# Three mixer layers on one core: attention heads of layers 2 and 3 interleaved with projections, and the vector chains rewritten

## The chip, the cores and the metric

The kernel runs on one core of one Trainium2 chip. The metric is device microseconds (us) of one execution on that core; three executions of the kernel before are given, and one further execution was profiled. The engines are named as the profile names them: PE multiplies matrices (PEld loads its stationary operand), DVE is the vector engine, ACT the activation engine, POOL is GpSimd, SP issues the DMAs. Matrix products write PSUM, which has eight banks of 128 x 512 numbers; everything else stands in SBUF.

## The reference, cut to what matters

256 tokens of width 1024 pass through a network in fp32. Layer 1 is a latent attention (8 heads) with a gated convolutional feed-forward net, layer 2 a differential attention (8 heads, two score maps each) with another such net, layer 3 a hybrid of two attentions of 8 heads each (one over a causal mask, one over the 64 best keys that an indexer picks), two sigmoid gates, and a mixture of 32 experts. The parts that the change touches:

```python
# layer 1: scores of a head, and rotation of part of queries and keys
sc = (qn @ k_nope + qr @ k_rope) * scale ; p = softmax(sc) ; o = p @ v ; out = o @ w_o
apply_rope(x): concat([x1*cos - x2*sin, x1*sin + x2*cos])
# layer 2: two maps j for each head, a distance penalty, and a difference of two softmaxes
sc = q_j @ k_j * scale - slope * dist ; p = softmax(sc)
a = p[0] - lam * p[1] ; o = a @ v
o = rms_norm(o, subln_g) * (1 - lam_init) ; out = o @ w_o
# layer 3: q, k rotated; moba = softmax over causal mask; dsa = softmax over the mask of the top 64 scores
mixed = sigmoid(ga) * (o_a @ w_proj_a) + sigmoid(gb) * (o_b @ w_proj_b)
x = x + mixed @ w_out ; x = x + hier_moe(rms_norm(x))
# rms_norm: x * rsqrt(mean(x*x) + eps) * gain
```

## The kernel before, in words

Every weight matrix is streamed in pieces of at most 128 x 2048 numbers. For each piece SP issues two DMAs into `raw` (a ring of 4, `load`), ACT copies it rounded into `high` (`high_of`, L1123), POOL subtracts to get `low` (`lows`, L552), and PE makes three products for each tile, high by high, low by high and high by low (`product`, L590 to L592). A piece's place in `high` comes free when PE has used it (`pieces_used`). The order of the pieces is fixed in `W`, and all five engines walk through it in their own hand-written program; the banks that a group of products uses are dealt out by `plan()`, either in turn or by a list of bank numbers.

`attention` exists once for each of PE, DVE and ACT, and runs over steps s with the heads staggered. In step s PE makes the scores of head s (L689), then whatever `beside(s)` holds, then the transposes of the probabilities of head s-2 (L702), then the product with the values of head s-3 (L714 or L721). DVE adds the bias to the scores of head s (L1609), takes the largest of each row (L1613), multiplies it by minus the scale (L1614), and, for head s-1, takes reciprocals of the sums (L1625) and scales the probabilities (L1630 and L1635 with two maps, L1637 with one). ACT makes the exponentials (L1210), with the sums as an accumulated output, and moves the transposed probabilities out of the bank (L1160).

Layer 1 is already interleaved: `mla_beside` puts the next heads' projections, and then the output projection, among the steps of its attention. In layer 2 the order is: 8 pieces of queries and keys, attention with all 4 pieces of values in step 1, a wait for all 8 heads, the normalisation of the heads (`refined` over 16 sums, two multiplications L1768), transposes, and the 4 pieces of the output projection. In layer 3 it is: projections and rotations (`rope`, two products and an addition, L1579 to L1587, in SBUF), attention `moba_att` with gate a in step 1, gate b, during which DVE picks the top keys (L1821 to L1827), attention `dsa_att` with the projection of branch a in step 1, the projection of branch b, then the sum of both (L1851, `mixed_ready`), its transposes and the last projection. After it come a router and the experts: `four_pairs` on SP streams the experts' weights into eight slots, the first of which waits for `mixed_ready`; PE works through 16 pairs of experts.

`refined(dst, src, width, n)` improves ACT's reciprocal root by one Newton step, with four DVE instructions on 128 x n numbers (L1479 to L1484), the last three each behind the one before.

## Time and profile before

| | |
|---|---|
| median of 3 executions | 1425.67 us (1424.09 to 1430.08) |
| the profiled execution | 1426.64 us, of which 1424.8 us are the span of its instructions |
| PE busy | 1331.2 us (93%) |
| DVE, ACT, POOL busy | 557.5, 545.0, 570.0 us |
| granted PE clock, mean | 0.978 of full speed |

The profile's span runs from the first to the last instruction. Layer 1's mixer takes it up to about 129 us, the first feed-forward net to 319, layer 2's mixer from 332.3 (its first product) to 471.3, the second net to 668, layer 3's mixer from 680 to 932, the router to 957, the experts to 1413. A group of equal instructions is shown with its count, its busy time and what ended the idle time of its engine before it; in the view of waits, the time is that of the engine on the left.

### The profile page before, as it was taken

The numbers are of one execution on the slowest core, as the hardware profiler recorded it, in microseconds if no ns is written. First come the engines' busy times: TensorE is split into PE (matmuls) and PEld (weight loads), VectorE is DVE, ScalarE is ACT, GpSimd is POOL, SyncE is SP. The second block draws the span as 40 slices with busy tenths as digits, with TensorE's granted clock in tenths as the row PEclk, the third lists the DMA queues.
The fourth block names the chain that finished last, engine by engine and source line by source line (L and its number), as shares of the span: only waits on it lengthen the run. The fifth ranks groups of instructions, "written<-read, shape, count | busy, mean of one in ns | idle before, by whom it ended". The sixth has DMA issues, their size and how long they took to land.

```text
span 1424.8 us, 19820 instructions
## 1 busy us (share of the span) xinstructions
PE 1331.2 (93%) x7721; PEld 970.8 (68%) x7721; DVE 557.5 (39%) x1199; ACT 545.0 (38%) x850; POOL 570.0 (40%) x132
## 2 busy tenths in 40 slices
PE   6999999999977899999999897889999999999996
PEld 5767999998856799998888574674454454444442
DVE  4543444443264444445456487241121111112112
ACT  4553655555455455555454645211111111111112
POOL 5532888885642398787568552300000000000000
PEclk9999999999998999999999998989999999999999
DMA  7631665654531286664345421568999999999995
GB/s 265 211 89 59 198 187 187 197 200 156 177 118 30 71 245 188 188 196 155 132 165 179 146 89 59 222 250 341 423 422 423 422 423 422 423 423 423 423 423 229
DMA packets 164259, 341.20 MB, mean 239 GB/s; under 512 B 11001, under 2 KB 113754, under 8 KB 139610
## 3 DMA queue, kind: packets, MB, share of 16 engines
q1 hardware_dynamic: 164186, 340.18, 64.5%
q8 instruction: 51, 0.84, 0.2%
q14 instruction: 22, 0.18, 0.0%
HBM read 339.10 MB, written 1.05 MB: 239 GB/s over the span
## 4 chain that ended last, share of the span: by engine, by line
PE 78%; DVE 9%; DMA 7%; ACT 2%; SPq 2%; issue 1%; POOL 1%; ACTq 0%; DVEq 0%
PE bank L590 16%; PE bank L592 16%; PE bank L591 16%; PE bank L1054 12%; DMA ring<-in_w 6%; PE bank L1078 6%; PE bank L1005 4%; PE bank L689 2%; SPq L525 2%; PE bank L600 1%; PE bank L1035 1%; PE bank L721 1%; DVE att L1613 1%; DVE room L1609 1%; DVE xn L1637 1%
## 5 line engine op out<-in xcount | busy, mean ns | idle before, releaser
L552 POOL TENSOR_TENSOR low<-raw,high 128x2048 fp32r<-128x2048 f32 (+4 forms) x128 | 569.8, 4479 | 349.0 <-ACT high L1123 349.0
L590 PE MATMUL bank<-xh,high 128*128 128x256 f32 x872 | 243.6, 279 | 6.4 <-POOL low L552 4.1
L1123 ACT ACTIVATE high<-raw 128x2048 fp32r<-128x2048 f32 (+4 forms) x128 | 234.8, 1847 | 26.5 <-PE bank L590 18.4
L591 PE MATMUL bank<-xl,high 128*128 128x256 f32 x872 | 242.7, 278 | 0.0
L592 PE MATMUL bank<-xh,low 128*128 128x256 f32 x872 | 242.6, 278 | 0.0
L1054 PE MATMUL bank<-ring,room 128*64 128x512 f32 x768 | 228.3, 595 | 6.4 <-DMA ring<-in_w 4.8
L590 PEld LDWEIGHTS bank<-xh,high 128*128 128x128 f32 x872 | 163.8, 188 | 9.4 <-POOL low L552 4.5
L592 PEld LDWEIGHTS bank<-xh,low 128*128 128x128 f32 x872 | 165.1, 189 | 0.0
L591 PEld LDWEIGHTS bank<-xl,high 128*128 128x128 f32 x872 | 163.8, 188 | 0.7
L590 PE MATMUL bank<-high,xh 128*128 128x512 f32 (+4 forms) x400 | 153.9, 385 | 10.4 <-DVE xl L1502 4.8
L592 PE MATMUL bank<-high,xl 128*128 128x512 f32 (+4 forms) x400 | 151.3, 378 | 0.0
L591 PE MATMUL bank<-low,xh 128*128 128x512 f32 (+4 forms) x400 | 150.6, 376 | 0.0
L1054 PEld LDWEIGHTS bank<-ring,room 128*64 128x64 f32 x768 | 71.3, 137 | 113.8 <-issue 113.8
L1078 PE MATMUL bank<-ring,room 128*64 128x512 f32 x384 | 113.5, 595 | 0.7 <-ACT room L1440 0.7
L590 PEld LDWEIGHTS bank<-high,xh 128*128 128x128 f32 x400 | 76.4, 191 | 27.2 <-issue 8.2
L592 PEld LDWEIGHTS bank<-high,xl 128*128 128x128 f32 x400 | 76.1, 190 | 14.5
L591 PEld LDWEIGHTS bank<-low,xh 128*128 128x128 f32 x400 | 76.3, 191 | 13.5
L1440 ACT ACTIVATE room<-bank 128x512 f32<-128x512 f32 x16 | 9.6, 598 | 193.7 <-PE bank L1065 193.7
L591 PE MATMUL bank<-low,hh 128*128 128x512 f32 x192 | 75.4, 393 | 0.0
L592 PE MATMUL bank<-high,hl 128*128 128x512 f32 x192 | 75.2, 392 | 0.0
L590 PE MATMUL bank<-high,hh 128*128 128x512 f32 x192 | 75.2, 391 | 0.0
L1296 ACT ACTIVATE room<-bank,room 128x256 f32<-128x256 f32 x64 | 32.7, 562 | 107.4 <-PE bank L592 106.8
(208 smaller groups left out, 1821.2 us busy)
## 6 DMA issues: line engine op xcount, KB each, us to landing
ring<-in_w SPq DMA_DIRECT2D x144, 1024.0 KB, 24.3
raw<-in_ffn_w_up SPq DMA_DIRECT2D x88, 512.0 KB, 4.9
room<-in_w SPq DMA_DIRECT2D x24, 1024.0 KB, 21.1
xspare<-in_w SPq DMA_DIRECT2D x24, 1024.0 KB, 26.0
raw<-in_ffn_w_down SPq DMA_DIRECT2D x44, 512.0 KB, 3.9
raw<-in_w_in SPq DMA_DIRECT2D x44, 512.0 KB, 4.2
raw<-in_diff_w_qkv SPq DMA_DIRECT2D x24, 512.0 KB, 4.6
raw<-in_mla_w_o SPq DMA_DIRECT2D x8, 512.0 KB, 5.1
```

What stands on the lines that cost most here:

```text
L525: sp.dma_start(halves[c][a].unsqueeze(1), w[:, bass.ds(8 * i + (2 * j + e), 1), a * HALF:a * HALF + HALF]).then_inc(arrived[c][a], 16)
L552: pool.tensor_tensor(low[:, p % PARTS, 0:n], raw[:, p % RING, 0:n], high[:, p % PARTS, 0:n], ALU.subtract).then_inc(low_ready, 1)
L590: first = pe.matmul(out_, a[0], b[0], start=start, stop=False)
L591: pe.matmul(out_, a[0], b[1], start=False, stop=False)
L592: return first, pe.matmul(out_, a[1], b[0], start=False, stop=stop)
L600: ins = pe.transpose(b[0:cols, at:at + rows], src, ident[0:rows, 0:rows])
L689: ins = pe.matmul(b[:, t * S:t * S + S], qs[n][:, t * P:t * P + P], ks[n], start=n == 0, stop=n == len(qs) - 1)
L1005: ins = pe.matmul(bank[2 + k // 4][:, P * (k % 4):P * (k % 4) + P], xn[:, t, P * k:P * k + P], Sel[:, t].rearrange("p e c -> p (e c)"), st ...
L1054: ins = pe.matmul(bank[x][CAP * e:CAP * e + CAP, :], XgT[:, k, CAP * e:CAP * e + CAP], rows_of(j, x, e, k, EF), start=k == 0, stop=k == KT ...
L1078: ins = pe.matmul(bank[1 + hf][CAP * e:CAP * e + CAP, :], hidT[:, k, CAP * e:CAP * e + CAP], rows_of(j, 2, e, k, D)[:, 512 * hf:512 * hf + ...
L1123: act.activation(high[:, p % PARTS, 0:n], raw[:, p % RING, 0:n], ACT.Copy).then_inc(high_ready, 1)
L1296: act.activation(fbuf[b][a], bank[b][:, a * S:a * S + S], ACT.Identity, bias=par(3, a), scale=par(1, a)).then_inc(centre, 1)
```

## The change

Three things are done. **Layers 2 and 3 are interleaved as layer 1 was.** In layer 2 five pieces of queries and keys (of eight) come ahead of the attention; the other three and the four pieces of values lie one in each of steps 0 to 6, and the output projection is cut into four pieces, of which each is made as soon as two heads are normalised: in steps 8 and 10, and two behind the loop. The normalisation is done for two heads at a time (`outputs_scaled`, DVE steps 5, 7, 9, 11), straight from the bank. In layer 3 the two attentions become one of 16 heads; the values of branch b and the two gates lie in steps 0 to 9, one piece each, projection a in steps 10 and 12, projection b in step 16 and behind the loop; the picking of the top keys is spread over DVE's steps 0 to 7. **The scores are made negative or subtracted the other way**, so that DVE's smallest value of each row goes to ACT as it is and the multiplication L1614 is gone; the exponentials take `scale=-1`, and scale factors move into copies. In layer 2 the exponentials of the second map stay in the bank of their scores (`held`) until DVE adds them. **DVE's forms change:** the probabilities are scaled by `tensor_scalar` with an accumulated output that nothing reads; `refined` and the factors of the second map work on single numbers (128 x 1); `rope` multiplies in place in the bank and adds from the bank. Semaphores `down_ready` and `roped` give way to the banks' own.

```diff
+QKV = ["q0", "k0", "q1", "k1", "q2", "v0", "k2", "v1", "q3", "v2", "k3", "v3"]
...
+    def diff_beside(s):
+        if s in (6, 8, 10):
+            groups(f"diff_t{s // 2 - 3}", 1, [2])
+        if s in (0, 4):
+            groups(f"diff_v{s // 4}", 2, [4, 5])
+        elif s in (1, 3, 5):
+            groups(f"diff_q{s}", 1, [6])
+        elif s == 8:
+            groups("diff_o", 4, [4, 5, 6, 7])
+
+    attention("diff_att", diff_beside, ([0, 1, 7], 2, 3), paired=True)
...
+    attention("hyb_att", hyb_beside, ([0, 1], 2, 3))
...
+            def diff_beside(s):
+                if s in (6, 8, 10):
+                    outputs_transposed(s // 2 - 3)
+                if s in (0, 2, 4, 6):
+                    by_token(G[f"diff_v{s // 4}"], W["qkv"] + 5 + s, X, [4], [512], k_from=2 * (s % 4), k_all=KT)
+                elif s in (1, 3, 5):
+                    two_heads(G[f"diff_q{s}"], W["qkv"] + 5 + s)
+                elif s in (8, 10):
+                    moved(pe, G[f"diff_t{s // 2 - 4}"])
+                    square_out("diff_o", W["diff_wo"], X, s // 2 - 4, 1)
...
+            moved(pe, G["diff_t2"])
+            square_out("diff_o", W["diff_wo"], X, 2, 1)
+            outputs_transposed(3)
+            moved(pe, G["diff_t3"])
+            square_out("diff_o", W["diff_wo"], X, 3, 1)
...
+            def hyb_beside(s):
+                if s < 2:
+                    by_token(G["vb"], W["vb"] + s, X, [4], [512], k_from=4 * s, k_all=KT)
+                    if s == 0:
+                        rotated("kb")
+                elif s < 10:
+                    name = ("ga0", "ga1", "gb0", "gb1")[s // 2 - 1]
+                    by_token(G[name], W["vb"] + s, X, [4], [512], k_from=4 * (s % 2), k_all=KT)
+                elif s in (10, 12):
+                    projected("a", s // 2 - 5)
+                elif s == 16:
+                    projected("b", 0)
...
# ACT
             def head_out(g, hd, b):
...
+                if hd % 2:
+                    full(act, g)
+                    for x in range(4):
+                        at = 2 * (hd - 1) + x
+                        squares(ss_o[:, at:at + 1], b[:, P * x:P * x + P], score[:, x // 2, P * (x % 2):P * (x % 2) + P],
+                                pair_squares)
+                    act.wait_ge(pair_squares, 2 * (hd + 1))
+                    guess(rs_o[:, 2 * hd - 2:2 * hd + 2], ss_o[:, 2 * hd - 2:2 * hd + 2], P)
...
# DVE
             def refined(dst, src, width=D, n=2):
 
-                v2, a = st[:, 32:32 + n], st[:, 48:48 + n]
-                dve.tensor_scalar(v2, src, -0.5 / width, -0.5 * EPS, ALU.mult, ALU.add)
+                v2, a = ([st[:, at + x:at + x + 1] for x in range(n)] for at in (32, 48))
+                y = [dst[:, x:x + 1] for x in range(n)]
+                for x in range(n):
+                    ins = dve.tensor_scalar(v2[x], src[:, x:x + 1], -0.5 / width, -0.5 * EPS, ALU.mult, ALU.add)
+                link(ins)
                 guesses[0] += 1
                 dve.wait_ge(guessed, guesses[0])
-                link(dve.tensor_tensor(a, dst, dst, ALU.mult))
-                link(dve.tensor_tensor(a, a, v2, ALU.mult))
-                link(dve.scalar_tensor_tensor(dst, a, 1.5, dst, ALU.add, ALU.mult))
+                for x in range(n):
+                    ins = dve.tensor_scalar(a[x], y[x], y[x], v2[x], ALU.mult, ALU.mult)
+                link(ins)
+                for x in range(n):
+                    ins = dve.tensor_scalar(y[x], a[x], 1.5, y[x], ALU.add, ALU.mult)
+                link(ins)
...
+                link(dve.scalar_tensor_tensor(xr, xr, scale, cb, ALU.mult, ALU.mult))
+                a, b = x, swapped[:, 0:nh * HD]
...
+                dve.tensor_tensor(dst, a, b, ALU.add).then_inc(bank_moved[BANK[g]], 1)
...
-                            link(dve.tensor_reduce(att[:, 0, c, j, :], src, AX, ALU.max))
-                        dve.tensor_scalar(att[:, 1, c, 0:maps, :], att[:, 0, c, 0:maps, :], -scale, None,
-                                          ALU.mult).then_inc(neg_max, 1)
+                            ins = dve.tensor_reduce(att[:, 1, c, j, :], src, AX, ALU.min)
+                        ins.then_inc(neg_max, 1)
...
                         for t in range(NT):
                             p0, r0 = prob(hd, 0, maps, t), att[:, 3, c, 0, t:t + 1]
...
+                            ins = dve.tensor_scalar(p0, p0, r0, None, ALU.mult, ALU.add, accum_out=att[:, 0, c, 0, t:t + 1])
+                        if maps == 2:
+                            for t in range(NT):
+                                r1 = att[:, 3, c, 1, t:t + 1]
+                                ins = dve.tensor_scalar(r1, r1, st[:, 14:15], None, ALU.mult)
+                            link(ins)
+                            g = sc[hd, 1]
+                            for t in range(NT):
+                                p0 = prob(hd, 0, maps, t)
+                                ins = dve.scalar_tensor_tensor(p0, bank[BANK[g]][:, t * S:t * S + S], att[:, 3, c, 1, t:t + 1],
+                                                               p0, ALU.mult, ALU.add)
+                            ins.then_inc(bank_moved[BANK[g]], 1)
+                            moved(dve, g)
+                            ins = dve.tensor_copy(att[:, 0, c, 1, 0:1], att[:, 0, c, 0, 0:1])
                         ins.then_inc(probs, 1)
...
+            def outputs_scaled(m):
+                dve.wait_ge(pair_squares, 4 * m + 4)
+                r = rs_o[:, 4 * m:4 * m + 4]
+                refined(r, ss_o[:, 4 * m:4 * m + 4], P, 4)
+                g = A_["diff_att"][2][2 * m]
+                full(dve, g)
+                dve.tensor_tensor(otok[:, :, S * m:S * m + S].rearrange("p t (j d) -> p j t d", d=P),
+                                  bank[BANK[g]][:, :].rearrange("p (j t d) -> p j t d", j=2, t=NT),
+                                  spread(r3(r, b=NT), 2, NT, P), ALU.mult).then_inc(bank_moved[BANK[g]], 1)
                 moved(dve, g)
+                dve.tensor_copy(st[:, 27:28], r[:, 0:1]).then_inc(o_ready, 1)
```

## Rows read from the trace of the kernel before

**Rows 1.** The page: GB/s that the DMAs moved, in 40 slices.

```profile
GB/s 265 211 89 59 198 187 187 197 200 156 177 118 30 71 245 188 188 196 155 132 165 179 146 89 59 222 250 341 423 422 423 422 423 422 423 423 423 423 423 229
```

**Rows 2.** Chain that ended last, near its end: start us, us, what.

```profile
1368.95 29.54 DMA ring<-in_w
```

**Rows 3.** Windows: busy us (xcount) of PE, PEld, DVE, ACT, POOL; clock, DMA share, GB/s.

```profile
332.30:376.10 43.80, 43.77 (x384) 43.57 (x384) 2.04 (x7) 20.18 (x18) 36.69 (x8) 1.00 0.63 212
379.00:401.20 22.20, 22.20 (x97) 17.91 (x96) 8.75 (x15) 11.13 (x22) 15.22 (x4) 1.00 0.28 100
401.20:442.50 41.30, 25.90 (x145) 21.21 (x145) 32.01 (x73) 26.89 (x101) 7.20 (x2) 0.79 0.27 74
762.80:904.40 141.60, 125.22 (x542) 90.15 (x541) 94.70 (x179) 73.70 (x131) 64.88 (x14) 0.93 0.28 97
798.00:825.60 27.60, 20.85 (x89) 11.83 (x88) 20.80 (x46) 17.03 (x42) 5.60 (x2) 0.88 0.25 88
825.60:847.80 22.20, 22.20 (x97) 17.95 (x96) 21.24 (x52) 9.25 (x8) 12.96 (x3) 1.00 0.25 87
860.10:893.10 33.00, 23.37 (x90) 12.92 (x89) 23.53 (x48) 17.11 (x44) 8.56 (x2) 0.79 0.10 32
```

**Rows 4.** Waits of PE, 376 to 475 us: us in total, times, longest.

```profile
PE bank L702 <- DVE xn L1635: 13.3, 6, 5.5
```

**Rows 5.** Waits of PE, 775 to 906 us.

```profile
PE bank L702 <- DVE xn L1637: 14.9, 8, 6.3
```

**Rows 6.** Timeline of layer 2's attention: start us, us, instructions [idle before <-releaser].

```profile
403.76 1.14 PE L689 MATMUL bank<-room 64*128 64x256 f32 x8
...
406.13 2.29 DVE L1614 TENSOR_SCALAR att<-att 128x4 f32<-128x4 f32 x1
...
410.39 1.12 PE L702 MATMUL bank<-cs,xn 128*128 128x128 f32 x4 [5.48 <-DVE xn L1635]
...
413.67 0.62 DVE L1630 TENSOR_SCALAR xn<-xn,att 128x256 f32<-128x256 f32 x2
413.75 0.19 ACT L1210 ACTIVATION_READ_ACCUMULATOR xn<-room,att 128x1 f32 x1
...
414.33 0.88 DVE L1635 SCALAR_TENSOR_TENSOR xn<-xn,att 128x256 f32<-128x256 f32 x2
...
415.12 0.68 DVE L1609 SCALAR_TENSOR_TENSOR room<-cs,bank 128x512 f32<-128x512 f32 x1
...
415.84 0.69 DVE L1613 TENSOR_REDUCE att<-room 128x2 f32<-128x512 f32 x1
415.94 1.16 PE L714 MATMUL bank<-room 128*128 128x128 f32 x8
```

**Rows 7.** Timeline, DVE beside POOL: start us, us.

```profile
380.33 0.69 DVE L1613 TENSOR_REDUCE att<-room 128x2 f32<-128x512 f32 x1
381.05 2.18 DVE L1614 TENSOR_SCALAR att<-att 128x4 f32<-128x4 f32 x1
...
800.78 4.50 POOL L552 TENSOR_TENSOR low<-raw,high 128x2048 fp32r<-128x2048 f32 x1 [1.68 <-ACT high L1123]
800.80 0.16 DVE L1625 RECIPROCAL att<-att 128x2 f32<-128x2 f32 x1
800.99 4.44 DVE L1637 TENSOR_SCALAR xn<-xn,att 128x256 f32<-128x256 f32 x1
```

**Rows 8.** Timeline of PE in layer 3's first attention, one head without a wait.

```profile
817.25 1.13 PE L689 MATMUL bank<-room 64*128 64x256 f32 x4
818.34 0.66 PE L702 MATMUL bank<-cs,xn 128*128 128x128 f32 x4
818.93 1.08 PE L721 MATMUL bank<-room 128*64 128x256 f32 x4
```

**Rows 9.** Timeline of ACT: the load of a function table.

```profile
785.25 1.28 ACT L1160 ACT_TABLE_LOAD   x1
```

**Rows 10.** Chain that ended last, in layer 1's entry: start us, us, what.

```profile
30.08 2.60 DVE st L1483
```

More of the change, by code:

```diff
@@ L125, in attention @@
                 for j in range(maps):
-                    sc[s, j] = one(banks and banks[0][(s + j) % len(banks[0])])
+                    sc[s, j] = one(banks and banks[0][(maps * s + j) % len(banks[0])])
             beside(s)
@@ L474, in _ @@
             ffn(0, behind0)
[L475 to L479 removed]
+            for x, name in enumerate(QKV):
+                n = int(name[1])
+                if name[0] == "v":
+                    piece = (4 * (n % 2), 4, 2048 + 512 * (n // 2), 512)
+                else:
+                    piece = (0, 8, 1024 * (name[0] == "k") + 256 * n, 256)
+                weights(W["qkv"] + x, A["diff_w_qkv"][0], [piece])
+                if x == 4:
+                    pre_gains(3, A["norm_g"][1, 2])
+                    post_gains(2, A["norm_g"][1, 1])
             square(W["diff_wo"], A["diff_w_o"][0])
@@ L1196, in _, with attention @@
             heads_done = [0]
-            def attention(name, scale, biased, output, between=None):
+            def attention(name, biased, output, between=None):
                 heads, maps = STAGES[name]
@@ L1216, in attention @@
                                     ins.then_inc(bank_moved[BANK[sc[s, 0]]], 1)
-                    if between:
+                    if between and maps == 1:
                         between(s)
-                    if s == heads and name != "moba_att":
+                    if s == heads and name in ("mla_att", "hyb_att"):
                         load_table(ACT.Abs_reciprocal_sqrt)
-                    if 2 <= s < heads + 2:
+                    if maps == 1 and 2 <= s < heads + 2:
                         g = tr[s - 2]
@@ L1791, in rotate @@
                     full(dve, G[last + "_t"] + t)
[L1792 removed]
+                    rope(G[name] + t, t, 8, rr[:, t, :])
             rotate("qa", "ki")
@@ L1826, in _ @@
-            link(dve.tensor_scalar(selm, work[0], -2e38, -NEG, ALU.is_le, ALU.mult))
-            link(dve.scalar_tensor_tensor(selm, selm, NEG, caus, ALU.add, ALU.add))
-            def gate_a():
-                for g in range(G["ga"], G["ga"] + 4):
-                    moved(dve, g)
-                for t in range(NT):
-                    for hf in range(2):
-                        g = G["pa"] + 2 * t + hf
-                        full(dve, g)
-                        x = siga[:, t, 512 * hf:512 * hf + 512]
-                        dve.tensor_tensor(x, bank[BANK[g]][:, :], x, ALU.mult).then_inc(bank_moved[BANK[g]], 1)
@@ L1839, in _, with output, hyb_beside @@
-            attention("dsa_att", HD_SCALE, lambda s: (selm, 1.0), output(xl, xh), gate_a)
-            for g in range(G["gb"], G["gb"] + 4):
-                moved(dve, g)
+            def output(g, hd, b):
+                at = 64 * (hd % 2)
+                low_, high_ = ((hl, hh), (xl, xh))[hd // 8]
+                low_part(g, low_[at:at + 64, hd % 8 // 2, :], high_[at:at + 64, hd % 8 // 2, :], b[at:at + 64, 0:S])
+            def hyb_beside(s):
+                if s < TOPK // 8:
+                    for t in range(NT):
+                        ins = dve.max(top8[:, t, :], work[s % 2][:, t, :])
+                    link(ins)
+                    for t in range(NT):
+                        ins = dve.match_replace(work[1 - s % 2][:, t, :], top8[:, t, :], work[s % 2][:, t, :], -3e38)
+                    link(ins)
+                if s == 7:
+                    link(dve.tensor_scalar(selm, work[0], -2e38, -NEG, ALU.is_le, ALU.mult))
+                    link(dve.scalar_tensor_tensor(selm, selm, NEG, caus, ALU.add, ALU.add))
+                if s == 13:
+                    for n in range(2):
+                        for t in range(NT):
+                            moved(dve, G[f"ga{n}"] + t)
+                    for t in range(NT):
+                        for hf in range(2):
+                            g = G["pa"] + 2 * t + hf
+                            full(dve, g)
+                            x = siga[:, t, 512 * hf:512 * hf + 512]
+                            dve.tensor_tensor(x, bank[BANK[g]][:, :], x, ALU.mult).then_inc(bank_moved[BANK[g]], 1)
@@ L1842, in _ @@
+            moved(dve, G["kb"] + 1)
+            attention("hyb_att", lambda s: (selm if s >= 8 else caus, -1.0), output, hyb_beside)
+            for n in range(2):
+                for t in range(NT):
+                    moved(dve, G[f"gb{n}"] + t)
             for t in range(NT):
```

346 lines of the change are left out of this document (161 added, 185 removed).

## The prediction, made before the kernel was run

> **What bounds the kernel now.** I began with the page: PE is busy for 93% of the span, the other engines for 40% or less. The slices of GB/s then show two regimes [rows 1]: up to the 27th of 40 slices the rate follows what PE asks for, behind that it stands at 422 to 423, the stream of the experts' weights at its limit. In the chain of waits its longest DMA link near the end is 29.54 us [rows 2]. So the last third goes by that stream, and nothing in the experts can get faster. But the stream has a starting point: its first slots wait for `mixed_ready`, at the end of layer 3's mixer, as PE's own work on router and experts does. Whatever the three mixers save moves stream and PE earlier by the same time. The question is therefore how much PE time the mixers lose.
>
> The windows show that [rows 3]. In the dense stretches (332.3 to 376.1, 379 to 401.2, 825.6 to 847.8) PE is busy to the last hundredth at clock 1.00. In the three attentions behind them it isn't: 25.90 of 41.30 us at clock 0.79, 20.85 of 27.60 at 0.88, 23.37 of 33.00 at 0.79. The views of waits name the reason: PE's transposes L702 wait for DVE's probabilities, 13.3 us in layer 2, 14.9 us in layer 3 [rows 4, 5]. The timeline shows the price of each: 5.48 us without work, and then the same four transposes take 1.12 us [rows 6] where they take 0.66 beside steady work [rows 8]: the lower of PE's two levels, 1.2 for 2.4 GHz.
>
> Why is DVE late? In one head of layer 2, L1614 works on 4 numbers per partition and takes 2.29 us [rows 6]. It also takes 2.18 us behind a reduce over 512 numbers that took 0.69; in layer 3 L1637 takes 4.44 us, as long as the piece of POOL (4.50) that began 0.2 us ahead of it, while the reciprocal between the two took 0.16 [rows 7]. The same form took 0.62 us for two of 256 numbers where POOL was still by L1630 [rows 6]. So `tensor_scalar` from SBUF to SBUF waits for POOL's piece; reduce, reciprocal and forms that read a bank don't.
>
> **Layer 2.** The stage runs from 332.3 to 471.3, 139.0 us. What PE must do in it: 8 pieces of queries and keys, 43.8; 8 pieces of values and of the output projection at 22.20 / 4 = 5.55, 44.4 [rows 3]; 8 heads of 1.14 + 0.66 + 1.16, some overlapped, 2.9 each, 23.2 [rows 6, 8]; 16 output transposes as four groups of 0.66, 2.6. Sum 114.0, so 25.0 us are lost now: 15.4 as idle time in the attention [rows 3], the rest in the normalisation behind it, the slow clock and between stages.
>
> The weave puts one piece beside each of steps 0 to 6. A step of PE is then 5.5 + 2.9 = 8.4 us. What DVE needs for a step afterwards: per map 0.68 + 0.69, so 2.7; reciprocals 0.2; two accumulating `tensor_scalar`; two on single numbers and a copy, each near the reciprocal's 0.16, so 0.5; two of 0.44 from the bank, 0.9 [rows 6, 7]. No row has the accumulating form. Its lower bound is L1630's 0.31; its upper one, where it doesn't wait, 0.69 (the reduce over 512, which also adds up, twice as wide); where it waits, 4.44 [rows 7]. I take 0.31 + 0.19, as ACT pays 0.19 to read its accumulator [rows 6], so 1.0 for two. Together 5.5 us with the gaps, under 8.4: PE no longer waits in these steps. L1614 goes from the chain altogether.
>
> The Trainium skill, "SBUF — State Buffer", section "Who interferes with whom", says that `tensor_scalar` can take the pair of ports that GpSimd uses, but not in the form that also writes out its accumulator. The rows on L1614 and L1637 agree with its first half [rows 7]; none shows its second.
>
> What PE still waits for. Step 7 has nothing beside: PE needs 2.9 us, DVE 2.7 for the last scores, 2.6 for the probabilities, and then `outputs_scaled` (12 instructions on single numbers, 1.8, and a product over 512, 0.7): 9.2 with gaps, including 1.1 from PE's scores to the first of it. The transposes of step 8 therefore wait 6.2 us. In step 10 they wait for ACT's four squares (1.8, an estimate: a read of 0.19 and as much work as a third of an exponential's), a table load of 1.28 [rows 9], the guess, 0.3, and DVE's 2.5, less PE's 1.9 of other work: 3.9. Behind the loop the last transposes wait for 2.0. The pause of 6 us costs clock as the one before did (0.5 us per 1.1 us of work until it returns, 1.2 in all), and 0.3 for the rest. That leaves 13.6 of the 25.0: **a gain of 11.4**. Bounds: 8 left (table load and squares hidden, clock kept), 17; or 20 with the first rival.
>
> **Layer 3.** From 762.8 to 904.4, 141.6 us [rows 3]. Must: 14 pieces at 5.55, 77.7; 16 heads of 2.76 (from 817.25 to the next start, [rows 8]), 44.2; the transposes of `kb`, 1.0. Sum 122.9, lost 18.7. The weave gives ten steps a piece, and some later ones a projection: 8.3 us for PE. DVE needs 0.68 + 0.69 + 0.2 + 1.0, and an eighth of the picking, 21.24 / 8 = 2.7 at most [rows 3]: 5.2, and a low part. It fits. POOL makes one piece of 4.5 us per step and fits. ACT has the eight changes between sigmoid and exponential, 1.28 each [rows 9], hidden under steps of 8.3. The mask `selm` keeps two forms that wait for POOL, up to 9 us in step 7; its probabilities are wanted in PE's step 9, 4.7 us later than that allows: hidden. What stays: steps 13 to 15, where gate a puts four products of 0.7 on DVE between heads, 4; the end of the loop, 2. **Gain 12.7**; bounds 3 and 11 left.
>
> **Layer 1 and the rest.** In the entry's chain `refined` has an instruction of 2.60 us on a few numbers [rows 10]; three stand in a row, and most of their time lies beside keys and values. I take 1.3 for them and for L1614's disappearance; bounds 0 and 2.6. `refined` has 6 instructions of about 0.16 for 4 elsewhere, nothing. The rotation in the bank lies under dense products, nothing; if the bank then came free too late it would cost up to 0.7 (a product over 512) per piece, four of them. Three pieces of queries and keys and four of values change their place in SP's queue only by order: the ring of 4 is refilled as PE frees places, and a piece per 8.4 us is less than the 5.5 of now, so SP and its DMAs aren't late. The two waits on banks in place of `down_ready` and `roped` come with the addition that the old ones came with: nothing.
>
> Sum: 11.4 + 12.7 + 1.3 = 25.4, from the profiled 1424.8 of span to 1399.4; the execution around it adds 1.8, the median shown is 1.0 lower than that, 1425.67, so **1400**.
>
> **The rivals.** *Single numbers still wait for POOL.* `refined`, the factors of the second map and the copies ahead of `probs` are such forms, and no row has one of 128x1 beside POOL; the nearest is L1614 on 4 numbers, which waits [rows 7]. Against it speaks only that the reciprocal doesn't, which is another operation. A wait is between 0 and 4.5 us, on the mean half of it in the half of the time that POOL works; two places per step bring DVE from 5.5 to about 9 us in layer 2, over PE's 8.4, and one in each `outputs_scaled`. It loses 6 to 8: 1407. By the Trainium skill, "VectorE: DVE Perf Modes", section "What auto-detection actually checks", a single-source form qualifies where the outermost dimensions that aren't 1 are both even or equal; whether a single number is such a case it leaves open.
>
> *Fewer stalls than I left.* If step 8 and step 10 find their outputs ready, most of 13.6 + 6 goes: between 1381 (all) and 1392.
>
> *The weave gives back what it gains.* Heads two steps apart, banks dealt out by hand (three for two maps of scores, one held until DVE's addition) and ACT's longer steps can each make PE wait by 1 us per step; over 18 steps this leaves 1413 to 1425.
>
> *Slower: DVE becomes the bound.* If the accumulating form takes the port as L1637 does, every step pays one piece of POOL: 5.5 + 4.6 and 1.3 for the single numbers behind it, 11.4 for 8.4 in layer 2 over eight steps, +24; 5.2 + 4.6 = 9.8 for 8.4 over ten in layer 3, +14. From 1400 that is **1438**. It decides from a DVE step of about 10 us; below that the old losses outweigh it. For it: before, L1637 waited for the whole piece with the same operands. Against: the reduce, which adds up, didn't.
>
> **How the numbers follow.** My forecast 0.60, single numbers 0.18, fewer stalls 0.09, gain given back 0.08, slower 0.05. The forecast's own bounds (8 to 17 and 3 to 11 left, 0 to 2.6) add to 1390 to 1410; with the single numbers' case and half of the weave's the range is **1389 to 1415**, with the far ends of three rivals outside. What a measurement can tell from no change is about 0.5%, 7 us: faster means under 1418.5. That holds for the forecast, the first two rivals and half of the third: 0.90; the same 0.06; slower 0.04.
>
> **What would show it.** PE's waits on probabilities gone from steps 0 to 6; in layer 2 one of about 6 us and one of 4 at the output transposes. The accumulating `tensor_scalar` at 0.5 with its read, whether POOL works or not; forms on single numbers at 0.15 beside POOL. Clock 1.00 in both attentions but for the end of layer 2's. Stages of about 127.5 us (layer 2) and 129 (layer 3); feed-forward nets and the experts' stage as long as before. Wrong if a form on DVE still takes 2 to 4.5 us beside POOL in a step, if PE waits at L689 for a bank or a score, or if the experts' stage grows by what the mixers saved.

## The result, and the profile after

The changed kernel takes 1415.76 us (median of five, 1414.73 to 1416.78), the kernel before beside it 1427.53 us (five, 1424.09 to 1430.82): a ratio of 0.9921, 95% interval 0.9906 to 0.9935. The gain is 11.8 us where 25.4 were predicted; the time lies 0.8 us outside the predicted range. The profiled execution has a span of 1415.0 us against 1424.8.

The two interleaved stages first, as windows: length, then busy time (and count) of PE, PEld, DVE, ACT, POOL, granted clock, DMA share, GB/s. The kernel before, layer 2 from its first product to the end of its last projection, and layer 3 from its first interleaved piece to the end of its last projection:

```profile
332.30:471.17 138.87, 119.33 (x757) 104.91 (x757) 51.11 (x108) 70.81 (x156) 73.40 (x16) 0.94 0.39 128
762.81:904.15 141.34, 124.96 (x539) 89.90 (x538) 94.54 (x178) 73.69 (x131) 64.88 (x14) 0.93 0.28 97
```

The same stages of the changed kernel, two stretches inside the first, and the second cut in two:

```profile
332.76:465.55 132.79, 117.86 (x753) 103.80 (x754) 56.15 (x182) 74.59 (x154) 73.41 (x16) 0.94 0.45 143
425.50:430.73 5.23, 5.23 (x19) 4.68 (x19) 3.04 (x12) 2.29 (x2) 0.00 (x0) 0.51 0.00 0
441.55:447.66 6.11, 6.11 (x21) 5.34 (x21) 0.79 (x2) 2.49 (x2) 0.61 (x1) 0.50 0.01 3
757.50:847.04 89.54, 88.40 (x389) 65.88 (x389) 49.60 (x137) 60.61 (x96) 53.94 (x12) 1.00 0.42 141
847.04:895.30 48.26, 39.17 (x150) 26.50 (x150) 22.02 (x57) 17.53 (x39) 9.94 (x3) 0.86 0.07 22
757.50:895.30 137.80, 127.56 (x538) 92.38 (x538) 71.62 (x194) 78.13 (x135) 63.88 (x14) 0.95 0.30 99
```

Layer 2 has become 6.1 us shorter (11.4 predicted), layer 3 only 3.5 (12.7 predicted). Steps 0 to 10 of layer 3, which all have a piece and end at 847.04, run as predicted: PE busy for 88.40 of 89.54 us at clock 1.00. Nearly everything is lost in the last 48 us, where most steps have no piece and the clock is 0.86.

The waits of PE in the two stages (us in total, times, longest) answer to [rows 4, 5]:

```profile
PE bank L749 <- DVE room L1849: 13.4, 3, 7.1
PE bank L624 <- DVE xl L1582: 1.6, 1, 1.6
...
PE bank L757 <- DVE xl L1580: 6.5, 5, 2.6
PE bank L757 <- DVE hl L1580: 1.5, 1, 1.5
PE bank L624 <- DVE room L1669: 1.1, 1, 1.1
PE bank L624 <- DVE xl L1580: 1.1, 1, 1.1
```

The waits for probabilities are gone. In their place stand waits of the value products (L749 in layer 2, L757 in layer 3) for their output bank: in layer 2 until the pair before is normalised (L1849), in layer 3 until DVE has taken the low part of the head before (L1580). The plan gives both attentions one bank for outputs, number 3. In these two layers the kernel before dealt all eight in turn.

What follows such a wait is seen in PE's timeline: eight value products behind the 7.09 us, and the same eight where PE came from a piece.

```profile
425.50 2.05 PE L749 MATMUL bank<-room 128*128 128x128 f32 x8 [7.09 <-DVE room L1849]
...
435.29 1.06 PE L749 MATMUL bank<-room 128*128 128x128 f32 x8
```

2.05 us for 1.06: the lower of the two levels, and by the windows it stayed for 5.23 us of work here and 6.11 us behind the wait of 4.68 in step 9 (clock 0.51 and 0.50).

DVE's forms did what was predicted. Two accumulating multiplications beside a piece of POOL (DVE and POOL in the timeline):

```profile
412.18 0.48 DVE L1710 TENSOR_SCALAR_CACHE_REDUCE xn<-xn,att 128x256 f32<-128x256 f32 x1
...
412.50 4.61 POOL L586 TENSOR_TENSOR low<-raw,high 128x2048 fp32r<-128x2048 f32 x1 [3.40 <-ACT high L1183]
...
412.59 0.08 DVE L1710 DVE_READ_ACCUMULATOR xn<-xn,att 128x1 f32 x1
412.59 0.47 DVE L1710 TENSOR_SCALAR_CACHE_REDUCE xn<-xn,att 128x256 f32<-128x256 f32 x1
...
412.99 0.33 DVE L1714 TENSOR_SCALAR att<-att,st 128x1 f32<-128x1 f32 x2
```

The second one begins 0.09 us behind the start of the piece and takes 0.47 us, where L1637 took 4.44 [rows 7]; two instructions on single numbers take 0.33 us together while the piece still runs.

### The profile page after: what moved, and what is told of

It reads as the page before. It is cut to its first block, busy times and chain, and to the rows that moved or that the text cites. A ratio compares the mean times of both kernels' runs of the same rounds, so it can differ in the third digit from the quotient of the medians.

```text
span 1415.0 us, 19947 instructions
## 1 busy us (share of the span) xinstructions
PE 1330.8 (94%) x7717; PEld 970.4 (69%) x7717; DVE 518.4 (37%) x1323; ACT 553.7 (39%) x852; POOL 567.4 (40%) x132
## 4 chain that ended last, share of the span: by engine, by line
PE 81%; DMA 7%; DVE 6%; ACT 2%; SPq 2%; issue 1%; POOL 1%; ACTq 0%; DVEq 0%
PE bank L624 16%; PE bank L626 16%; PE bank L625 16%; PE bank L1114 12%; PE bank L1138 6%; DMA ring<-in_w 6%; PE bank L1065 3%; PE bank L723 3%; SPq L559 2%; PE bank L757 2%; PE bank L634 2%; PE bank L1095 1%; POOL low L586 1%; PE bank L653 1%; PE bank L749 1%
## 5 line engine op out<-in xcount | busy, mean ns | idle before, releaser
L624 PE MATMUL bank<-high,xh 128*128 128x512 f32 (+4 forms) x400 | 158.2, 395 | 10.5 <-DVE xl L1580 4.7
L625 PE MATMUL bank<-low,xh 128*128 128x512 f32 (+4 forms) x400 | 153.5, 384 | 0.0
L1114 PEld LDWEIGHTS bank<-ring,room 128*64 128x64 f32 x768 | 71.5, 137 | 113.8 <-issue 113.8
L1220 ACT ACTIVATE room<-bank 128x512 f32<-128x512 f32 (+2 forms) x74 | 41.0, 575 | 93.4 <-PE bank L634 36.6
```

Of the source, the lines that this page charges most:

```text
L624: first = pe.matmul(out_, a[0], b[0], start=start, stop=False)
L625: pe.matmul(out_, a[0], b[1], start=False, stop=False)
L1114: ins = pe.matmul(bank[x][CAP * e:CAP * e + CAP, :], XgT[:, k, CAP * e:CAP * e + CAP], rows_of(j, x, e, k, EF), start=k == 0, stop=k == KT ...
L1220: act.activation(dst, src, func, scale=scale).then_inc(bank_moved[BANK[g]], 1)
```

## The experiments

Three questions were open: whether the fall of the clock costs what the windows suggest, whether the one output bank is what makes layer 3's steps wait, and which half of the change, the forms or the interleaving, brought the gain. All times below stand beside runs of the kernel before on the same chip (medians 1427.50 to 1427.76 us).

### The changed kernel again

> The changed kernel once more, on the chip of the runs beside it. In its first profile TensorE's products of 128x256 came every 113.6 ns in the second feed-forward net and every 118 ns in layer 2, in the kernel before it was the other way round, which is worth 2 to 5 us and has no part of the change behind it. If that spacing belongs to the program, it comes out the same here; if it is drawn anew in each execution, it changes places. Time 1414 to 1417 us in either case.

It took 1413.99 us (1412.12 to 1415.86; ratio 0.9897, 0.9872 to 0.9921). Its two stages, against which the edits are held:

```profile
332.75:463.12 130.37, 115.44 (x753) 101.74 (x753) 56.16 (x182) 74.63 (x154) 73.36 (x16) 0.95 0.45 145
753.90:891.68 137.78, 127.55 (x538) 92.02 (x538) 71.63 (x194) 78.19 (x135) 63.92 (x14) 0.95 0.29 99
```

The 240 products of 128x256 ahead of layer 2's attention came every 113.8 ns this time (from one start to the next), against 118.1 ns in the first profile: 27.4 for 28.4 us. So this spacing is drawn anew in each execution. The other 1.4 us of the 2.4 that layer 2 is shorter lie behind the wait in step 7: the same 149 products take 38.68 us to the end of the stage at a mean clock of 0.87, where they took 40.05 at 0.85. How long the clock stays low behind the same wait is not the same in each execution either. A difference of 2 us in a layer, or of some 4 us in a single execution, thus has no part of a change behind it. Stages are therefore compared below, and the whole time only by its medians.

### Products that nothing reads in the waits

```diff
+                        if name == "diff_att" and s in (7, 9):
+                            moved(pe, G["diff_t0"])
+                            keep_clock(*((26, bank[6]) if s == 7 else (17, bank[0])))
+                        if name == "hyb_att" and s in (14, 15, 18):
+                            keep_clock(10 if s == 14 else 4, bank[(s + 1) % 2], hl)
                         if by_tokens:
...
+            keep_clock(4, bank[0], hl)
             projected("b", 1)
```

> The changed kernel with products that nothing reads (512 columns, 0.23 us each) in TensorE's waits for the output bank: 26 and 17 of them in steps 7 and 9 of layer 2, 10, 4 and 4 in steps 14, 15 and 18 of layer 3, 4 behind its loop. All waits end when they did before. My theory: behind these waits the same work took 5.3 us longer in layer 2 and some 6 us in layer 3, because the granted clock fell to half; with the dummies it stays up, and the time falls by 8 to 11 us, to 1404 to 1408. Rival one: the clock falls for a reason of its own, or comes back as late: no gain, and the clock of those stretches as low. Rival two: the dummies run past the end of the waits and cost what they give: within 2 us of the changed kernel.

1406.95 us (1405.44 to 1408.32; ratio 0.9845, 0.9821 to 0.9868), 7.0 us less than the run beside it; a little under the 8 to 11 expected. The windows of layer 2, of the work behind step 7's wait, and of layer 3:

```profile
334.22:461.52 127.30, 122.35 (x795) 107.04 (x796) 56.08 (x182) 74.62 (x154) 73.39 (x16) 1.00 0.46 149
426.86:433.00 6.14, 6.14 (x33) 5.31 (x34) 3.04 (x12) 2.49 (x2) 1.94 (x1) 1.00 0.00 0
751.88:884.88 133.00, 127.26 (x559) 92.56 (x559) 71.63 (x194) 78.18 (x135) 63.95 (x14) 1.00 0.31 103
```

```profile
426.86 1.16 PE L754 MATMUL bank<-room 128*128 128x128 f32 x8 [1.09 <-DVE room L1855]
```

The clock is 1.00 in both stages, the eight value products behind the wait take 1.16 us for 2.05, and the stages are 3.1 and 4.8 us shorter than in the repetition (130.37, 137.78), though DVE's and ACT's work is the same (71.63 and 78.18 us busy in layer 3, as before the edit). Only PE does more, and its wait in step 7 ends 92.6 us into the stage as it did (92.7). Layer 2 had the slow spacing here (118.1 ns); against the first profile, which had it too, it is 5.5 us shorter. The stretches at half speed there give 5.23 × 0.49 + 6.11 × 0.50 = 5.6 us. So the price of the low clock is shown, and not argued.

### Low parts ahead of the scores in layer 3

```diff
                 for s in range(heads + 4):
+                    if s >= 4 and output and name == "hyb_att":
+                        output(ou[s - 4], s - 4, bank[BANK[ou[s - 4]]])
                     if s < heads:
...
-                    if s >= 4 and output:
+                    if s >= 4 and output and name != "hyb_att":
```

> The changed kernel, with VectorE in layer 3 subtracting the low part of a head's output ahead of the next head's scores and not behind them. My theory: in the steps of layer 3 without a piece TensorE's value product waits for the single output bank, which VectorE frees only behind the bias and the minimum of scores that TensorE itself has just made, so each such step is a chain of both engines (waits of 1.47, 1.47, 2.58 and 1.01 us); with the order turned these waits shrink by about 1.4 us each, and with them the fall of the clock behind the longest: 5 to 8 us faster than the changed kernel, 1407 to 1411. Rival: VectorE's length of a step is what counts, not the order in it: the scores come later by what the low part takes, and the time stays within 2 us.

The chain that this cuts, in the changed kernel's timeline of DVE and PE at step 11, which has no piece: bias, minimum, low part, and then the value product that had to wait for it.

```profile
847.15 0.69 DVE L1689 SCALAR_TENSOR_TENSOR room<-prow,bank 128x512 f32<-128x512 f32 x1 [5.47 <-PE bank L723]
847.87 0.69 DVE L1696 TENSOR_REDUCE att<-room 128x2 f32<-128x512 f32 x1
848.59 0.43 DVE L1580 TENSOR_TENSOR hl<-bank,hh 64x256 fp32r<-64x256 f32 x1
...
849.16 1.05 PE L757 MATMUL bank<-room 128*64 128x256 f32 x4 [1.47 <-DVE hl L1580]
```

With the order turned, layer 3's window and its two longest sums of waits:

```profile
759.94:891.43 131.49, 124.20 (x537) 89.87 (x537) 71.36 (x194) 77.97 (x135) 63.83 (x14) 0.97 0.31 104
```

```profile
PE bank L757 <- DVE xl L1580: 2.8, 3, 1.3
PE bank L736 <- ACT room L1220: 2.2, 2, 1.5
```

137.78 has become 131.49 us, 6.3 less, inside the expected 5 to 8. The waits for the bank fell from 8.0 to 2.8 us; 2.2 came back as waits for ACT's copy (L1220), so that all waits of PE fell from 10.2 to 7.2 us. The other half of the gain is the clock, 0.97 for 0.95. The median of the whole time doesn't show it (1413.76, 1410.03 to 1416.25, against 1413.99), and with four executions the time alone would have given the verdict to the rival. The profiled execution, the longest of the four, lost the gain elsewhere against the repetition's profile: 4.2 us in its first feed-forward net, which had the slow spacing (last section), 1.1 in layer 2, 1.2 between the two windows, and 2.0 between layer 3's window and the 24 filling products ahead of the router (44.9 us for 42.9). The others left no profile, so why the median did not move stays open. The stage decides here. In the time, the three edits together (below) are 6.2 us faster than the piece in step 7 alone, with layer 3 5.1 and layer 2 1.5 us shorter.

### The forms alone, in the order of before

```diff
                         dve.tensor_scalar(att[:, 1, c, 0:maps, :], att[:, 0, c, 0:maps, :], -scale, None,
-                                          ALU.mult).then_inc(neg_max, 1)
+                                          ALU.mult, ALU.add, accum_out=junk[:, 0, c, 0:1]).then_inc(neg_max, 1)
...
-                                ins = dve.tensor_scalar(p0, p0, r0, None, ALU.mult)
+                                ins = dve.tensor_scalar(p0, p0, r0, None, ALU.mult, ALU.add, accum_out=junk[:, 2, c, t:t + 1])
```

and likewise the two multiplications of the second map.

> The kernel before, order and all, with one part of the change alone: its tensor_scalar instructions on probabilities, on the factors of the second map and on the largest values also write out an accumulator, so that they don't wait for GpSimd's piece. My theory: of the waits of before three were waits for a piece (5.48, 4.86 and 6.27 us, each the first behind a dense stretch); they shrink by about 4 us each and the clock falls less: 10 to 15 us faster than before, 1410 to 1417, so that the forms alone bring about as much as the whole change and the interleaving nothing that is left. Rival: the waits were TensorE's work running out in an attention with nothing beside it; then the forms alone bring 3 us or less and the interleaving brought the rest.

1419.07 us (1414.80 to 1423.58; ratio 0.9939, 0.9917 to 0.9961): 8.5 us faster than before, neither 10 to 15 nor 3. The two stages, and PE's waits in them:

```profile
331.55:470.84 139.29, 119.86 (x757) 104.84 (x757) 49.56 (x140) 70.92 (x156) 73.47 (x16) 0.93 0.40 127
759.56:893.73 134.17, 125.60 (x539) 90.09 (x538) 82.21 (x226) 73.34 (x131) 65.11 (x14) 0.95 0.31 102
```

```profile
PE bank L703 <- DVE xn L1637: 13.1, 6, 4.1
...
PE bank L703 <- DVE xn L1639: 6.7, 10, 1.4
```

Layer 3 is 7.2 us shorter, more than the whole change gives it, with no interleaving at all: its waits fell from 14.9 [rows 5] to 6.7 us. Layer 2 gained nothing: its waits are 13.1 us, as good as before [rows 4]. The first fell from 5.5 to 4.1, and the others took it back: they are DVE's own work, which was busy for 24.51 of the 25.74 us between the first and the last of these waits' ends. A head takes 5.15 us there for 4.87 before, since two multiplications with an accumulator take longer than the 0.62 us of the plain ones.

### The interleaving without the accumulating form

```diff
-                            ins = dve.tensor_scalar(p0, p0, r0, None, ALU.mult, ALU.add, accum_out=att[:, 0, c, 0, t:t + 1])
+                            ins = dve.tensor_scalar(p0, p0, r0, None, ALU.mult)
...
-                            ins = dve.tensor_copy(att[:, 0, c, 1, 0:1], att[:, 0, c, 0, 0:1])
+                            ins = dve.tensor_copy(att[:, 0, c, 1, 0:1], att[:, 3, c, 0, 0:1])
```

> The changed kernel, interleaved as it is, with one part undone: the probabilities are scaled by tensor_scalar without the accumulator, as before. My theory: the form decides; beside a piece of GpSimd (4.5 us) each head then pays up to 4 us on VectorE, whose steps grow from 5.5 to about 9.5 us against TensorE's 8.3, in layer 3 for some eight heads and in layer 2 for some six: 10 to 20 us slower than the changed kernel, 1424 to 1434, so that the interleaving without the form is worth nothing or costs. Rival: beside a piece of its own TensorE has enough to do and hides the wait: within 3 us of the changed kernel.

1422.85 us (ten executions, 1414.38 to 1424.93; ratio 0.9958, 0.9940 to 0.9976), 8.9 us slower than the changed kernel's repetition and still 4.9 faster than before. Its stages, then two rows of its timeline and one of its waits in layer 2:

```profile
332.74:471.44 138.70, 119.49 (x753) 104.99 (x753) 66.83 (x166) 75.33 (x154) 73.72 (x16) 0.93 0.42 136
763.40:901.01 137.61, 127.65 (x537) 92.43 (x537) 78.66 (x162) 78.09 (x135) 64.26 (x14) 0.95 0.29 99
```

```profile
371.29 4.59 POOL L586 TENSOR_TENSOR low<-raw,high 128x2048 fp32r<-128x2048 f32 x1 [2.15 <-ACT high L1183]
...
372.51 3.79 DVE L1710 TENSOR_SCALAR xn<-xn,att 128x256 f32<-128x256 f32 x2
```

```profile
PE bank L723 <- DVE xn L1719: 4.8, 3, 2.2
```

The form waits for POOL again (3.79 us for two where the accumulating pair took 0.95), and layer 2 falls back to 138.70 us, the length of before. Layer 3 does not: 137.61 against 137.78 us; the view of its waits has none for probabilities, since there DVE's wait lies under a piece of PE. My theory holds for one stage and the rival for the other. The four kernels together:

| stage, us | order of before | interleaved |
|---|---|---|
| layer 2, forms that wait | 138.9 | 138.7 |
| layer 2, accumulating forms | 139.3 | 130.4 and 132.8 |
| layer 3, forms that wait | 141.3 | 137.6 |
| layer 3, accumulating forms | 134.2 | 137.8 |

In layer 2 neither half does anything without the other that single profiles can show. In layer 3 either half helps, and the interleaving, as it was written, costs 3.6 us on top of the forms.

### The normalisation ahead of the probabilities

In step 7 of layer 2 DVE calls `beside(s)`, which normalises, ahead of the block that scales the probabilities, and not behind it.

> The changed kernel, with VectorE in step 7 of layer 2 normalising the pair of heads ahead of the probabilities of head 6 and not behind them. My theory: TensorE's longest wait (7.09 us in step 7, for the one bank of outputs) ends with that normalisation, so it shrinks by the 2.3 us of the probabilities, to about 4.6, and the fall of the clock behind it is no longer: 2 to 3 us less in layer 2. Rival: the normalisation itself waits for ScalarE's table load and root, which end only then: no gain in the wait, and the probabilities later by 2.6 us.

```profile
334.32:464.27 129.95, 116.98 (x753) 103.18 (x753) 56.07 (x182) 74.58 (x154) 73.41 (x16) 0.95 0.45 146
```

```profile
PE bank L749 <- DVE room L1851: 11.4, 3, 5.1
```

The wait is 5.13 us for 7.09, and layer 2 took 129.95 us; the first profile of the changed kernel, with the same spacing of products (118.1 ns), has 132.79. The 2.8 us agree with the expectation: 2.0 are the wait, and the rest is no more than what the clock changed between two executions of one kernel. The time doesn't show them (1416.56, 1413.72 to 1419.02; ratio 0.9911, 0.9883 to 0.9940). It stays at one profile.

### A piece in step 7

```diff
-QKV = ["q0", "k0", "q1", "k1", "q2", "v0", "k2", "v1", "q3", "v2", "k3", "v3"]
+QKV = ["q0", "k0", "q1", "k1", "v0", "v1", "q2", "k2", "q3", "k3", "v2", "v3"]
...
-                if s in (0, 2, 4, 6):
-                    by_token(G[f"diff_v{s // 4}"], W["qkv"] + 5 + s, X, [4], [512], k_from=2 * (s % 4), k_all=KT)
-                elif s in (1, 3, 5):
+                if s in (0, 1, 6, 7):
+                    by_token(G[f"diff_v{s // 4}"], W["qkv"] + 4 + s, X, [4], [512], k_from=4 * (s % 2), k_all=KT)
+                elif s in (2, 3, 4, 5):
```

> The changed kernel with four pieces ahead of layer 2's attention and eight in it, so that step 7 has one too (values of heads 4 to 7 in steps 6 and 7, the transposes of the first pair a step later). My theory: the 7.09 us in step 7 were TensorE with nothing to do; the piece of 5.6 us fills them, the wait falls to about 1.5 us, and the clock stays up behind it: 6 to 8 us faster in layer 2 than the changed kernel, near 1407. Rival: the wait reappears at the next place that needs the same normalisation or the same probabilities (step 8), and the gain is under 3 us.

1409.85 us (1405.43 to 1411.52; ratio 0.9875, 0.9850 to 0.9900). Layer 2, and its waits:

```profile
332.88:457.41 124.53, 114.23 (x752) 100.77 (x753) 56.16 (x182) 74.37 (x154) 73.25 (x16) 0.99 0.47 152
```

```profile
PE bank L749 <- DVE room L1852: 7.8, 3, 4.7
```

5.8 and 8.3 us less than in the two profiles of the changed kernel (8.3 with the same slow spacing); the sum of waits falls from 13.4 to 7.8 us, and the clock of the stage is 0.99. The piece fills the wait, and it doesn't come back at step 8.

### Three edits together

The piece in step 7, the low parts first, and 17 products that nothing reads in step 9 of layer 2.

> Three edits together: the piece in step 7, the low parts ahead of the scores in layer 3, and 17 products that nothing reads in the wait of step 9 of layer 2. If the stages are independent, as my theory has it, the gains add: 6 to 8 in layer 2, 2 for the clock behind step 9, 6.3 in layer 3 (which the profile of that edit alone showed between the first product beside and the transposes of the sum): 14 to 16 us faster than the changed kernel, 1398 to 1402. Rival: the experts' stream, and not TensorE, sets the end once the mixers are this short: then the experts' stage grows by what the mixers save and the time stays at 1407.

1403.65 us (1402.31 to 1405.55; ratio 0.9832, 0.9806 to 0.9858):

```profile
335.12:458.15 123.03, 116.71 (x769) 102.47 (x770) 56.18 (x182) 74.36 (x154) 73.29 (x16) 1.00 0.48 154
746.87:879.55 132.68, 126.14 (x538) 91.09 (x537) 71.34 (x194) 77.98 (x135) 63.86 (x14) 0.96 0.30 103
```

10.3 us less than the repetition, where 14 to 16 were expected; in the stages 7.3 and 5.1, with layer 2 in the slow spacing (118.2 ns) here and in the fast one in the repetition. The rival is out: from the 24 filling products ahead of the router to the end it is 478.1 us here (922.45 to 1400.5), 478.1 in the changed kernel (936.9 to 1415.0) and 478.7 in the kernel before (946.04 to 1424.8). What a mixer saves arrives at the end.

### The two causes that the prediction had left out, alone

Dummies (products that nothing reads) in steps 7 and 9 of layer 2, and the low parts first in layer 3, with the pieces where the change put them.

> The changed kernel with only the two edits that remove what my prediction had left out: products that nothing reads in the waits of steps 7 and 9 of layer 2 (26 and 17, against the fall of the clock), and in layer 3 the low parts ahead of the scores. Where the pieces lie is unchanged. If the fall of the clock and the chain through the one output bank are where the predicted gain went, they add: about 4 us in layer 2 (of the 7 us that dummies in both layers gave) and 6.3 in layer 3, to 1403 to 1406, near the 1400 that was predicted. Rival: the two overlap, since each run alone removed the same low clock; then 1407, as with the dummies in both layers.

1405.55 us (five, 1403.90 to 1407.06; ratio 0.9846, 0.9822 to 0.9870), inside the expected 1403 to 1406:

```profile
332.18:459.46 127.28, 122.34 (x795) 107.04 (x796) 56.05 (x182) 74.55 (x154) 73.32 (x16) 1.00 0.47 149
752.18:883.88 131.70, 123.34 (x538) 89.61 (x538) 71.36 (x194) 77.98 (x135) 63.85 (x14) 0.99 0.31 104
```

The two edits add, to the same lengths as alone (127.30 and 131.49), though the time alone, with 1407 inside its spread, would not rule out the rival.

### A faster version

The three edits, and in layer 3 dummies (6, 2, 4 and 4 in steps 14, 15, 18 and behind the loop) and other banks for the values of branch b.

```diff
-            groups("vb", 2, [4, 5])
-            groups("kb_t", 2, [6, 7])
+            groups("vb", 2, [6, 7])
+            groups("kb_t", 2, [4, 5])
```

> The three edits of the last run (piece in step 7, low parts first, dummies in step 9), and two more in layer 3: 6, 2, 4 and 4 products that nothing reads in steps 14, 15 and 18 and behind the loop, and values of branch b in banks 6 and 7 instead of 4 and 5, where the rotation of the last keys still holds its banks when the first piece begins (a wait of 1.15 us). Expected: that wait gone, clock of layer 3's last 25 us at 1.00: 2 to 4 us faster than that run, 1400 to 1402. Rival: the dummies keep the clock but lengthen the waits by as much: 1403 to 1404.

1401.88 us (five, 1398.94 to 1405.23; ratio 0.9827, 0.9803 to 0.9851), faster than both kernels; against the three edits it is 1.8 us by the medians, within both spreads. Layer 2 is as with the three edits (123.10 us). The wait of 1.15 us in step 0 of layer 3 is gone, and the clock of its last 25 us is 0.93 where the three edits had 0.83, not 1.00 as expected:

```profile
746.14:877.23 131.09, 127.36 (x553) 92.32 (x553) 71.36 (x194) 77.81 (x135) 63.93 (x14) 0.99 0.30 104
```

## Why the prediction was wrong, step by step

**What bounds the kernel: right.** The stage from the filling products ahead of the router to the end kept its length in every run (477 to 479 us), and the savings of the mixers reached the end.

**The forms: right in kind, nearly in size.** 0.47 to 0.48 and 0.08 for the read against 0.5; single numbers 0.14 to 0.28 each, the same inside POOL's pieces and outside, against 0.15. The rivals of a form that still waits and of DVE as the bound fell with that: L1710 and L1714 run beside POOL's piece without a wait. Even with the form that waits the interleaved kernel takes 1422.85 us and not the 1438 of the last rival: layer 2 pays 5.9 us for it (138.70 for 132.79) where 24 were feared, and layer 3 hides the wait. By the Trainium skill, "SBUF — State Buffer", section "Who interferes with whom", the accumulating form doesn't take the shared pair; the trace agrees (0.47 us beside a piece of 4.61). Where the Trainium skill, "VectorE: DVE Perf Modes", section "What auto-detection actually checks", left single numbers open, the trace decides: they don't wait.

**Layer 2's waits: right in size, wrong in place.** 6.2 and 3.9 us were predicted at the output transposes of steps 8 and 10; they stand one step earlier, at the value products of steps 7 and 9, as 7.09 and 4.68. The same normalisation ends them, since it holds the output bank too. 2.0 behind the loop was 1.56, and 1.59 in step 5, also for the output bank, had been overlooked: 14.9 for 12.1.

**The clock: the term that failed.** "Costs clock as the one before did, 1.2 in all" was sized from a single pause and one group of transposes. The windows show half speed for 5.23 and 6.11 us of work in layer 2: 5.23 × 0.49 + 6.11 × 0.50 = 5.6 us. For layer 3 the sum had no such term at all, because its waits were thought to be short. They were (1 to 2.6 us), and in the first profile the clock stood at 1.00 up to 867.58; but five of them lay close together, and behind the longest it fell:

```profile
867.58:877.82 10.24, 9.23 (x23) 5.77 (x22) 4.30 (x16) 6.09 (x11) 4.52 (x1) 0.50 0.01 2
888.06:891.47 3.41, 3.28 (x8) 2.66 (x9) 0.24 (x1) 0.00 (x0) 0.00 (x0) 0.50 0.00 0
```

Half of the 9.23 and 3.28 us of PE's work there is 6.3 us. Products that nothing reads, put in the waits, brought back 5.5 us in layer 2 (at equal spacing) and 4.8 in layer 3, and 7.0 us in the time against the repetition.

**Layer 3's last steps: the second failure.** "What stays: 4 in steps 13 to 15, the end 2" counted DVE's work and not its order. PE's waits from step 11 on sum to 6.5 + 1.5 + 1.1 = 9.1 us: 5.1 in steps 13 to 15, 2.6 at the end, and 1.5 in step 11, for which the sum had nothing. 1.1 more stand in step 0, where the rotation in the bank holds the banks of the first piece; the prediction had priced just that at up to 0.7 us and then taken nothing. The cause is the single output bank together with the place of the low part behind the scores: turning the order took the wait of step 11 away and shortened others. In the longest, 2.58 us in step 14, four products of gate a on DVE (2.48 us) come between, as the prediction had said. The third rival named this mechanism (banks dealt out by hand make PE wait about 1 us per step, 1413 to 1425) and holds the measured time; it had a chance of 0.08. That its number fits is in part luck: PE waits in few of its 18 steps, and more of the loss is the clock's, which it did not have.

**Errors that went the other way.** A head costs PE less beside steady work than the rows of before had: 2.5 for 2.9 in layer 2 (0.43 + 0.99 + 1.07 from start to start), 2.60 for 2.76 in layer 3, together 8 × 0.4 + 16 × 0.16 = 5.8 us.

So layer 2: 127.6 predicted, − 3.2 for the heads, + 2.8 − 0.3 for waits, + 4.4 for the clock, + 1.1 for the spacing (240 products every 118.1 ns for 113.4 before) makes 132.4, measured 132.79. Layer 3: 128.9, − 2.6, + 4.2 for waits, + 6.3 for the clock makes 136.8, measured 137.80; most of the 1.0 left is that a piece took 5.6 us for 5.55. Between the two windows the second net gained 2.6 us (last section), and the projections ahead of layer 3's attention lost 2.3 (662.21 to 757.50 for 669.86 to 762.81), where nothing was predicted; in the repetition it was 0.7, so most of that isn't the rotation's but the clock's, which was low for 6.8 us there in the first profile and for 3.4 in the repetition. Layer 1 gave 0.8 (the first filling product behind it came at 125.8 for 126.6) against 1.3.

**What the edits say about the size.** Taking away the low clock of layer 2 and the chain of layer 3, and nothing else, brings 1405.55 us, 10.2 us of the 15.8 between forecast and measurement. The remaining 5.6 aren't attributed one by one; the waits of layer 2, 2.5 us over the sum, and the step-0 wait of 1.1 are among them.

## What to carry to other kernels

A long wait of the matrix engine (4.7 and 7.1 us here), or several short ones close together, costs its length and then a tail at half speed, so a weave should leave it no step without work; where it must wait, products that nothing reads bought back 7 us here. When attention heads are woven with other work, look at which bank the woven parts leave over: one output bank makes every step without a piece a serial chain, and the release of that bank belongs first in the vector engine's step. And try each half of a change alone: here the forms by themselves gave layer 3 more than the forms and the weave together.

## What the runs showed of the hardware

Products of 128x256 run in one of two rhythms that are set where a stretch begins and kept to its end: 113.6 or 117.8 ns from one start to the next, both at clock 1.00 (worked out from the starts). The second net of the kernel before and of the changed one, then the first net of the repetition and of the run with the low parts first; each fence is of one kernel.

```profile
496.06:669.86 173.80, 173.80 (x1225) 162.76 (x1225) 81.22 (x196) 95.41 (x121) 146.84 (x32) 1.00 0.64 195
```

```profile
490.97:662.21 171.24, 171.24 (x1225) 160.40 (x1226) 81.18 (x196) 95.48 (x121) 146.76 (x32) 0.99 0.64 198
```

```profile
151.18:320.80 169.62, 169.62 (x1225) 158.79 (x1226) 81.37 (x196) 95.53 (x122) 146.79 (x32) 1.00 0.66 204
```

```profile
150.73:324.50 173.77, 173.77 (x1224) 162.76 (x1225) 81.31 (x196) 95.35 (x121) 146.78 (x32) 1.00 0.65 200
```

In the second of these the clock was low for a moment at the start (0.99), which is why it is 171.24 and not 169.6: the 2.6 us that the second net gained are 4.2 of rhythm less 1.6 of clock. The same net with the same 1224 or 1225 products takes 169.6 or 173.8 us, and the same program has either, as layer 2 of the changed kernel showed in two executions. With two nets and the products ahead of layer 2's attention that is a spread of several us between executions; what picks the rhythm was not found.
